# Six late gate projections per layer: one fp32 product each, or three products of rounded parts

**Profiler page.** The page is one execution under the profiler, slowest core; times in us unless marked ns, Lnnn a source line. Parts: engine busy times, 40 slices in busy tenths (PEclk is TensorE's granted clock), DMA queues, the critical chain, the costliest instruction groups (busy, mean ns, idle before and its releaser), DMA issues.

```text
span 1876.3 us, 20725 instructions
## 1 busy us (share of the span) xinstructions
PE 1798.9 (96%) x8016; PEld 1369.8 (73%) x8016; DVE 1304.4 (70%) x1240; ACT 1017.2 (54%) x943; POOL 37.6 (2%) x68
## 2 busy tenths in 40 slices
PE   7999998999899999989999999999999999999997
PEld 5755546888777555578878878778788788788786
DVE  5645445454456444568888878888788898788886
ACT  3413343434344333347767667667677677676674
POOL 1100000000001000000000000000000000000000
PEclk9999999999999999989999999999999999999999
DMA  8425216554433351369989979989899899899890
GB/s 282 153 90 179 90 45 223 180 180 140 152 132 126 125 166 45 137 250 354 377 300 366 367 277 359 351 320 369 298 357 365 308 361 364 294 362 365 306 364 27
DMA packets 202604, 464.76 MB, mean 248 GB/s; under 512 B 6765, under 2 KB 20691, under 8 KB 202504
## 3 DMA queue, kind: packets, MB, share of 16 engines
q1 hardware_dynamic: 201348, 461.71, 68.6%
q10 hardware_dynamic: 1156, 1.61, 0.3%
HBM read 462.24 MB, written 1.06 MB: 247 GB/s over the span
## 4 chain that ended last, share of the span: by engine, by line
PE 84%; DVE 7%; issue 3%; ACT 3%; DMA 1%; POOL 1%; DVEq 0%; ACTq 0%; SPq 0%
PE ps L1876 55%; PE ps L1519 7%; PE ps L1547 5%; PE ps L1807 3%; PE ps L1554 2%; ACT w_hi L854 2%; PE ps L1980 2%; PE ps L1889 1%; PE ps L1679 1%; PE ps L1636 1%; PE ps L1949 1%; PE ps L1647 1%; PE ps L1682 1%; DVE hT L1318 1%; DVE w_lo L1336 1%
## 5 line engine op out<-in xcount | busy, mean ns | idle before, releaser
L1336 DVE TENSOR_TENSOR w_lo<-arena,w_hi 128x2048 fp32r<-128x2048 f32 (+1 forms) x345 | 782.6, 2272 | 206.5 <-ACT w_hi L854 205.6
L854 ACT CAST w_hi<-arena 128x2048 fp32r<-128x2048 f32 (+1 forms) x345 | 653.8, 1896 | 264.7 <-PE ps L1876 264.7
L1876 PE MATMUL ps<-w_hi,e_hi 128*128 128x512 f32 x896 | 359.4, 401 | 6.8 <-issue 5.3
L1876 PE MATMUL ps<-w_hi,e_lo 128*128 128x512 f32 x896 | 351.8, 393 | 0.0
L1876 PE MATMUL ps<-w_lo,e_hi 128*128 128x512 f32 x896 | 241.9, 392 | 0.0
L1876 PEld LDWEIGHTS ps<-w_hi,e_hi 128*128 128x128 f32 x896 | 168.7, 188 | 45.9 <-issue 9.5
L1876 PEld LDWEIGHTS ps<-w_lo,e_hi 128*128 128x128 f32 x896 | 168.8, 188 | 37.5
L1876 PEld LDWEIGHTS ps<-w_hi,e_lo 128*128 128x128 f32 x896 | 168.7, 188 | 36.2 <-issue 1.0
L1876 PE MATMUL ps<-w_hi,a_hi 128*128 128x512 f32 x536 | 168.9, 396 | 3.2 <-DVE a_lo L1310 3.2
L1876 PE MATMUL ps<-w_hi,a_lo 128*128 128x512 f32 x536 | 167.6, 394 | 0.0
L1876 PE MATMUL ps<-w_lo,a_hi 128*128 128x512 f32 x536 | 143.1, 392 | 0.0
(11 more groups left out here) (298 smaller groups left out, 1999.4 us busy)
## 6 DMA issues: line engine op xcount, KB each, us to landing
arena<-in_moe_w_gate_dram SPq DMA_DIRECT2D x56, 2048.0 KB, 10.2
arena<-in_moe_w_up_dram SPq DMA_DIRECT2D x56, 2048.0 KB, 10.4
arena<-in_moe_w_down_dram SPq DMA_DIRECT2D x56, 2048.0 KB, 9.6
arena<-in_w_in_dram SPq DMA_DIRECT2D x20, 2048.0 KB, 9.5
arena<-in_dense_w_gate_dram SPq DMA_DIRECT2D x5, 2048.0 KB, 8.2
arena<-in_dense_w_up_dram SPq DMA_DIRECT2D x5, 2048.0 KB, 7.8
arena<-in_dense_w_down_dram SPq DMA_DIRECT2D x5, 2048.0 KB, 7.8
arena<-in_nsa_cmp_w_dram SPq DMA_DIRECT2D x4, 2048.0 KB, 8.4
```

Source lines behind the costliest of these rows:

```text
L854: nc.scalar.copy(w_hi[q % SPLIT_BUFS][:, 0:w], src[:, w * half:w * half + w]).then_inc(hi_ready, 1)
L1336: V.tensor_tensor(w_lo[q % SPLIT_BUFS][:, 0:w], src[:, w * half:w * half + w], w_hi[q % SPLIT_BUFS][:, 0:w].bitcast(F32), ALU.subtract).th ...
L1876: ins = mm(out_, lhs, rhs, start=(opening and k == 0 and n == 0), stop=(closing and k == rows - 1 and n == len(which) - 1))
```

**Old kernel.**

| what | value |
|---|---|
| time, median of 3 runs | 1874.04 us (1873.92 to 1875.36) |
| the profiled execution, span | 1876.3 us |
| PE busy over the span | 1798.9 us (96%) |
| PEld, DVE, ACT busy | 1369.8, 1304.4, 1017.2 us |
| chain that ended last: PE, DVE, ACT | 84%, 7%, 3% |
| late and chunk-7 fp32 products (L1519), share of that chain | 7% |
| job loop of layer 0: first job scores to first `y` product | 166.32 to 258.39 us |
| granted PE clock in 200 to 250 us | 1.00 |

**Reference program.**

```python
h = rmsnorm(x, mix_norm[layer])                       # (1, 256, 1024) float32
proj = h @ w_in[layer]                                # 1024 x 5560
(sb_q, sb_k, sb_v, n_q, n_kc, n_vc, n_ks, n_vs, n_kw, n_vw, n_g,
 m_cq, m_ckv, m_kr, gate_logits) = jnp.split(proj, split_points, axis=-1)
...
g = jax.nn.sigmoid(gate_logits + b_gate[layer]).reshape(B, S, 3, D)
merged = g[:, :, 0] * y_sb + g[:, :, 1] * y_nsa + g[:, :, 2] * y_mla
x = x + merged @ w_out[layer]
```

**Change tried.** The 48 late products per layer become 144 products of fp32r parts: high input by high weight, input remainder by high weight, high input by weight remainder.

- The normed input `hT` is split once per layer, after chunk 7: ACT copies it to `g_hi` (four copies of 128x512, after chunk 7's first read-out and before the stick-breaking mixer's functions), DVE writes the remainder `g_lo` over `hT` (four operations, between the compressed keys and the stick-breaking mixer's sum).
- The weights are split in 24 pieces of 128x512: ACT rounds a piece into one of eight buffers in slot 0, DVE writes the remainder over the landed weights in slots 1 to 3. Four pieces are split ahead of the loop, the others at the end of ACT's and DVE's part of a step, three steps ahead of their use.
- As slot 0 now holds the buffers until chunk 10 is done, `wo` goes to slots 1 and 2, `wout` to slots 3 and 0, and the dense chunks start at slot 1.

```diff
-LATE_UNITS = [(c, t) for c in (8, 9, 10) for t in range(NT)]
+LATE_CHUNKS = (8, 9, 10)
 LATE_STEPS = STEPS - 2
+LATE_PIECES = [(c, k) for c in LATE_CHUNKS for k in range(KD)]
+N_PIECES = len(LATE_PIECES)
+PIECE_BUFS = KD
+LATE_PRODUCTS = [[(n // NT, n % NT) for n in range(NT * N_PIECES) if n * LATE_STEPS // (NT * N_PIECES) == s]
+                 for s in range(STEPS)]
+PIECE_LEAD = 3
+PIECES_BY_STEP = [[n for n in range(N_PIECES) if n * NT * LATE_STEPS // (NT * N_PIECES) - PIECE_LEAD == s]
+                  for s in range(STEPS)]
+PIECES_BEFORE = [n for n in range(N_PIECES) if n * NT * LATE_STEPS // (NT * N_PIECES) < PIECE_LEAD]
...
-        slots += [0, 1, 2, 3] + [0, 1, 2, 3]
+        slots += [0, 1, 2, 3] + [1, 2, 3, 0]
         if L == 0:
-            slots += [m % RING for m in range(len(DENSE_CHUNKS))]
+            slots += [(m + 1) % RING for m in range(len(DENSE_CHUNKS))]
...
@@ ACT, mixers
                 projection_out(L, 7, 0)
+                for t in range(NT):
+                    for h in range(2):
+                        nc.scalar.copy(g_hi[t][h][:, :, :], hT[:, 4 * h:4 * h + 4, P * t:P * t + P]).then_inc(g_hi_ready, 1)
...
+                def piece_rounded(n):
+                    if LATE_PIECES[n][1] == 0:
+                        weights_landed(act_e, (L, "in", LATE_PIECES[n][0]))
+                    if n >= PIECE_BUFS:
+                        act_e.wait_ge(late_used, L * N_PIECES + n + 1 - PIECE_BUFS)
+                    nc.scalar.copy(late_hi[:, n % PIECE_BUFS, :], late_piece(L, n)).then_inc(late_hi_ready, 1)
+
+                bank_written(act_e, (L, "proj", 7, NT - 1))
+                for n in PIECES_BEFORE:
+                    piece_rounded(n)
                 for s in range(STEPS):
                     if s < len(JOBS):
                         job_exp(L, s)
...
                     if 0 <= s - LAG_PV < len(JOBS):
                         job_out(L, s - LAG_PV)
...
+                    for n in PIECES_BY_STEP[s]:
+                        piece_rounded(n)
@@ DVE, mixers
+                bank_read(dve, (L, "proj", 7, 0))
+                for t in range(NT):
+                    for h in range(2):
+                        v = (slice(None), slice(4 * h, 4 * h + 4), slice(P * t, P * t + P))
+                        dve.wait_ge(g_hi_ready, 4 * L + 2 * t + h + 1)
+                        V.tensor_tensor(g_lo[v], hT[v], g_hi[t][h][:, :, :].bitcast(F32), ALU.subtract).then_inc(g_lo_ready, 1)
 
                 dve.wait_ge(stick_ln, L + 1)
                 V.scalar_tensor_tensor(out=stick_tmp[:, :, :], in0=stick, scalar=0.0, in1=stick_tmp[:, :, :],
...
+                def piece_remainder(n):
+                    dve.wait_ge(late_hi_ready, L * N_PIECES + n + 1)
+                    c_, k = LATE_PIECES[n]
+                    V.tensor_tensor(late_lo[:, c_ - LATE_CHUNKS[0], k, :], late_piece(L, n),
+                                    late_hi[:, n % PIECE_BUFS, :].bitcast(F32), ALU.subtract).then_inc(late_lo_ready, 1)
+
+                for n in PIECES_BEFORE:
+                    piece_remainder(n)
                 for s in range(STEPS):
                     if s < len(JOBS):
                         job_scores(L, s)
                     if 0 <= s - 1 < len(JOBS):
                         job_scale(L, s - 1)
...
+                    for n in PIECES_BY_STEP[s]:
+                        piece_remainder(n)
@@ PE
+            def late_product(L, n, t):
+                c, k = LATE_PIECES[n]
...
+                if t == 0:
+                    pe.wait_ge(late_lo_ready, L * N_PIECES + n + 1)
+                b = ps[:, bank(key), :]
+                hi = g_hi[t][k // 4][:, k % 4, :]
+                w_hi_k = late_hi[:, n % PIECE_BUFS, :]
+                mm(b, hi, w_hi_k, start=(k == 0), stop=False)
+                mm(b, g_lo[:, k, P * t:P * t + P], w_hi_k, start=False, stop=False)
+                ins = mm(b, hi, late_lo[:, c - LATE_CHUNKS[0], k, :], start=False, stop=False)
+                if t == NT - 1:
+                    ins.then_inc(late_used, 1)
...
-                    for unit, k in late[:1]:
-                        project(L, *unit, (k,))
+                    for n, t in late[:1]:
+                        late_product(L, n, t)
                     if 0 <= s - LAG_PV < len(JOBS):
                         job_value(L, s - LAG_PV)
-                    for unit, k in late[1:]:
-                        project(L, *unit, (k,))
+                    for n, t in late[1:]:
+                        late_product(L, n, t)
```

More of the change, by code:

```diff
@@ L51 @@
 STEPS = len(JOBS) + LAG_PV
-LATE_UNITS = [(c, t) for c in (8, 9, 10) for t in range(NT)]
+LATE_CHUNKS = (8, 9, 10)
 LATE_STEPS = STEPS - 2
[L55 to L58, removed]
+LATE_PIECES = [(c, k) for c in LATE_CHUNKS for k in range(KD)]
[3 more added lines that the diff above has]
+                 for s in range(STEPS)]
+LATE_GATES = [[(LATE_PIECES[n][0], t) for n, t in products if LATE_PIECES[n][1] == KD - 1] for products in LATE_PRODUCTS]
+PIECE_LEAD = 3
+PIECES_BY_STEP = [[n for n in range(N_PIECES) if n * NT * LATE_STEPS // (NT * N_PIECES) - PIECE_LEAD == s]
+                  for s in range(STEPS)]
+PIECES_BEFORE = [n for n in range(N_PIECES) if n * NT * LATE_STEPS // (NT * N_PIECES) < PIECE_LEAD]
+assert sorted(PIECES_BEFORE + sum(PIECES_BY_STEP, [])) == list(range(N_PIECES))
 def bank_uses():
@@ L87, in bank_uses @@
         use("proj", [(L, "c1"), (L, "c1t")] + [(L, "proj", 7, t) for t in range(NT)] + [(L, "c2")])
-        use("proj", [(L, "proj", *LATE_GATES[s]) for s in sorted(LATE_GATES)])
+        use("proj", [(L, "proj", *unit) for units in LATE_GATES for unit in units])
         use("proj", [(L, "y", t, h, m) for t in range(NT) for h in range(2) for m in range(3)])
@@ L224, in trunk @@
         h_lo = m_lo
+        g_hi = [[rounded(f"g_hi{t}{h}", [P, KD // 2, P], PROJ0 + t * IN_COLS + c0) for h, c0 in ((0, SBQ), (1, NQ))]
+                for t in range(NT)]
+        g_lo = nc.alloc_sbuf_tensor_at("g_lo", [P, KD, SEQ], F32R, offset=hT_at)
+        late_hi = rounded("late_hi", [P, PIECE_BUFS, 512], 0)
+        late_lo = rounded("late_lo", [P, len(LATE_CHUNKS), KD, 512], SLOT)
         ident = sb("ident", [P, P])
@@ L318, in trunk @@
         n_hi_ready, n_lo_ready = sem("n_hi_ready"), sem("n_lo_ready")
+        g_hi_ready, g_lo_ready = sem("g_hi_ready"), sem("g_lo_ready")
+        late_hi_ready, late_lo_ready, late_used = sem("late_hi_ready"), sem("late_lo_ready"), sem("late_used")
         in_hi_ready, in_lo_ready, in_used = sem("in_hi_ready"), sem("in_lo_ready"), sem("in_used")
@@ L391, in projection_half, with late_piece @@
             return arena[:, o:o + w], w
+        def late_piece(L, n):
+            c, k = LATE_PIECES[n]
+            return slot_view(slot_of((L, "in", c)), KD, 512)[:, k, :]
         def out_half(L, j):
@@ L426, in chunk_free @@
                 elif kind == "in":
-                    bank_written(sp, (L, "proj", key[2], NT - 1))
+                    bank_written(sp, (L, "proj", max(key[2], LATE_CHUNKS[-1] if key[2] == 7 else 0), NT - 1))
                 elif kind in ("small", "w1"):
@@ L743, in mixers @@
                         job_out(L, s - LAG_PV)
-                    if s in LATE_GATES and LATE_GATES[s][1] == 0:
-                        projection_out(L, *LATE_GATES[s])
+                    for c_, t in LATE_GATES[s]:
+                        if t == 0:
+                            projection_out(L, c_, t)
+                    for n in PIECES_BY_STEP[s]:
+                        piece_rounded(n)
                 for t in range(NT):
@@ L1184, in mixers @@
                             compressed_turned(L, i)
-                    if s in LATE_GATES and LATE_GATES[s][1] == 1:
-                        projection_out(L, *LATE_GATES[s])
+                    for c_, t in LATE_GATES[s]:
+                        if t == 1:
+                            projection_out(L, c_, t)
+                    for n in PIECES_BY_STEP[s]:
+                        piece_remainder(n)
                 def output_remainder(j):
@@ L1507, in turned_norm, with project @@
                         turn_residual((L, which, t, h), t, h)
-            def project(L, c, t, ks=range(KD)):
+            def project(L, c, t):
                 c0, w = CHUNKS[c]
                 key = (L, "proj", c, t)
-                if ks[0] == 0:
-                    bank_taken_over(pe, key)
-                    weights_landed(pe, (L, "in", c))
+                bank_taken_over(pe, key)
+                weights_landed(pe, (L, "in", c))
                 wv = slot_view(slot_of((L, "in", c)), KD, w)
                 b = ps[:, bank(key), 0:w]
-                for k in ks:
+                for k in range(KD):
                     mm(b, hT[:, k, P * t:P * t + P], wv[:, k, :], start=(k == 0), stop=False)
-                if ks[-1] == KD - 1:
+                done(add_gate_bias(L, c, b), key)
+            def late_product(L, n, t):
+                c, k = LATE_PIECES[n]
```

(9 more changed lines are left out.)

**Forecast.** The prediction took PE's time in the job loop as the bound. Per layer it summed 9.1 - 2.3 - 0.7 - 2.2 = 3.9 us, for two layers 7.8 us less, giving 1866 us, range 1858 to 1875.

**Outcome.** New time over old: 1.0023, so close to no change.

The changed kernel took 1877.90 us (median of 9, 1876.26 to 1879.93), the kernel before on the same chip 1874.04 us (1871.04 to 1876.11). The ratio is 1.0023, with a 95% interval of 1.0013 to 1.0033: slower by some 4 us, where 8 us less had been forecast. The time lies outside the range of 1858 to 1875.

A forecast was written before the change was run, and what follows sets the result against it.

The forecast's parts named there:

- What bounds the loop: Layer 0's job loop: the chain runs on PE nearly without a break for 92 us, so PE's time counts there.
- the round through ACT and DVE: Job loop: exponentials, copy, piece, remainder and maximum form one round, about as long as PE's shortened step; 2.2 us per layer.
- its strongest way to slower: ACT-DVE round exceeds PE's step in most of 23 steps: 18 us more, 1884 us; slower by over 0.2% given 0.14.
- The start of the loop: Four pieces ahead of the loop hold up the first job about 2 us on DVE; PE feels 0.7 per layer.
- The saving on PE: Late products in the loop: three fp32r take 0.67 us against 0.86; 0.19 saved on each of 48, 9.1 per layer.
- The input's remainder: Four DVE operations just ahead of the chain's step at 148.46 us, PE otherwise idle: they cost 2.3 us per layer.
- The splits' cost: A piece costs 0.47 us on ACT and 0.57 on DVE, together 11 and 14 us per layer; both have room on average.
- The moved slots: Weight loads: moving them should cost nothing, as `wo` is loaded behind chunks 8 and 9, well before 258 us.

**Why the prediction was wrong.**

**What bounds the loop: right for the kernel before, and it stopped being right.** The prediction took PE's time in the loop of attention jobs (from the first job's scores to the first `y` product) as what counts. After the change PE fell to 16.4 of 20 us busy between 180 and 200 us, and the chain ran through ACT and DVE.

**The step that failed most: the round through ACT and DVE, priced at 2.2 us per layer.** The prediction named it: in each step DVE waits for the weight piece that ACT rounds behind its copy of a turned job, and takes the next job's scores only then. It was sized as if it nearly kept pace with PE. It cost 7.1 us in layer 0 and 4.1 in layer 1, by the loops with the splits in them (95.0 and 92.9 us) and without (87.9 and 88.8). The granted clock was 0.97 in both of layer 1's loops, so the 4.1 us are the round's; in layer 0 it was 0.96 against 1.00, so up to some 3.5 of the 7.1 us are the clock's. In the trace DVE stood 23.0 us of layer 0's loop in that wait, and one round took 3.94 us where PE's steps had taken 3.2 to 3.4. With DVE's remainder moved one step later, and nothing else, the wait fell to 1.3 us, layer 0's loop from 95.0 to 88.6 us, layer 1's from 92.9 to 89.4, and the ratio to the kernel before from 1.0023 to 0.9982. This is the main cause of the measured outcome: the in-step wait for ACT costs about 7.7 us of the whole time (within some 3 us), more than the 4 us by which the kernel became slower. The amount of work isn't the cause: with 20 of the 24 splits left out in each layer the loops were a further 0.7 and 0.6 us shorter only. The prediction also named this round as its strongest way to slower, as longer than PE's step in most of the 23 steps, at 18 us more for both layers. The mechanism came true, though only in part: the exponentials of 10 of the 20 jobs stood in the chain of either layer, and behind them, where the jobs' steps are longer, PE led again. With the clock's part in them, the two loops lost 4.9 and 1.9 us more than had been allowed for the round.

**The clock, which the prediction left out, has a smaller part in it.** Over the loop of layer 0 PE was granted 0.96 of full speed after the change, 0.97 with the remainder later, and 1.00 before and without pieces in the loop. In the changed kernel the 10 us from 220 on were granted 0.84, a mix of the full 2.4 and the half 1.2 GHz: PE had stood still for 1.37 us until 224.91, and from 227 to 230 us it ran at the half. Breaks of PE in other places had the same behind them: in the second profile of the kernel before PE was busy 4.0 of the 6 us from 252 on, and ran at the half from 259. The Trainium skill, TensorE: Matmul & The Clock Gate (Part 1: The HAM clock gate), has the half rate as the state of an idle engine; the trace agrees in that both of these falls came right behind pauses of PE. Not every fall has one in the rows: in the first profile of the kernel before PE ran at the half from 164 to 166 us, with no break in its busy time from 158 us on.

**The start of the loop, priced at 0.7 us per layer.** With no weight pieces at all the loops fell from 87.9 and 88.8 us (four pieces ahead of them, none inside) to 85.5 and 86.6. The start costs 2.4 us in layer 0, at the same clock; the 2.2 us of layer 1 were taken between clocks of 0.97 and 0.99 and are in part the clock's. DVE takes the first job only behind four remainders, and PE's first late product waits for them. The mechanism was right, the size three times too small.

**The saving on PE, put at 9.1 us per layer.** Three fp32r products took 0.70 us in this loop, at 0.234 us each, where the dense stage had given 0.223; against 0.86 us that is 0.16 us saved per product and 7.7 us per layer, not 9.1. PE's busy time in layer 0's loop agrees: 89.5 us before, 81.9 with all weight pieces left out. With all of them left out, the loops lay 6.6 and 6.2 us below those of before. The remaining 1 to 1.5 us fits a place where jobs' compressed probabilities are turned: PE comes there earlier and stands for copies of DVE and ACT, about 1.9 us where it stood 0.69 before. That last part is read from one place of the trace and wasn't tested by itself.

**The input's remainder, priced at 2.3 us per layer: right.** The chain shows 2.48 us, and the stretch from the compressed keys' products to the first stick-breaking sum grew from 5.15 to 7.55 us. With these operations moved into idle time of DVE the kernel gained 2.6 us alone and 3.9 us beside the later remainder, where two layers were to give 4.6. In the trace only 1.4 us came back in each layer, as POOL's operation on the norm beside them took 1.18 us where it had taken 0.19.

**The splits' cost, put at 0.47 and 0.57 us each: too low.** A rounding of 128x512 took 0.62 us on ACT and a remainder 0.69 us on DVE, since a quarter of the elements doesn't take a quarter of the time. The Trainium skill, VectorE: DVE Perf Modes (The TRN2 errata), gives (N + 151) / 0.96 ns for an fp32 addition of two tensors, 691 ns for 512 elements; the trace agrees with 690 for the remainder, a subtraction. Back to back they cost the chain less, 2.48 us for four.

**The moved slots were to cost nothing: nothing contradicts it.** The chain shows no wait for a load in or right behind the loop; the first one is that for the next stage's weights behind the `y` products, 7.84 us where it was 8.59 before.

The sum, for layer 0's loop: before 92.1; the products and what they uncover give 6.6, the start takes 2.4, the splits in the loop as the change places them take 7.1: 95.0. For layer 1: 92.8 - 6.2 + 2.2 + 4.1 = 92.9. These terms are differences of single profiles, each with its own clock in it. Forecast were 92.1 - 9.1 + 0.7 + 2.2 = 85.9 for both.

The two loops are 3.0 us longer together, and the input's remainder adds 2.4 us in each layer, 7.8 us in all, where the times show 4 (2.4 to 6.2 by the interval). The stages outside the loops make up the difference. Layer 1's stick-breaking stage, up to the first scores, took 13.5 us against 11.1 and 9.5 in the two profiles of the kernel before, with more of it at the half clock. Against that, the stretch from layer 0's first `y` product to layer 1's compressed keys took 383.9 us against 388.6 and 386.5, and that from layer 1's first `y` product to the end 1114.9 against 1120.3 and 1117.6. The same two stretches took 384.1 to 386.6 and 1114.4 to 1117.8 us in the five other kernels with the moved slots. Whether the moved slots shorten them was not tested, and the cause stays open.

**What to carry to other kernels.**

Where engines run their lists in order, an operation that two of them share inside one step of a pipeline can tie their steps together, as 0.6 and 0.7 us of work per piece did here; give the second half a lag of its own, as other parts of the job have one. A balance of busy times (DVE 6.7, ACT 5.6 of 10 us in the changed kernel) says nothing of this: follow one full round through the lists and compare its length with the bounding engine's step. And look at the first steps and the odd ones by themselves: a saving taken from one steady stretch isn't there at the start, nor where the engine was covering another's latency.

**What the runs showed that was not expected.**

- The clock differs between executions in the same place: the sixteen records of chunk 7's first tile took 9.66 us in layer 0 in one profile of the kernel before and 8.76 in the other. In layer 1 the same two profiles have 8.76 and 7.06 us. The first difference is 0.9 us, the second 1.7 us, in one place of 1876.
- In layer 1 PE worked through the stick-breaking sums (the L1740 and L1741 of before) at 0.22 us per pair of records in the kernel before and for the most part at 0.43 us in the kernel after. PE had stood longer ahead of them, as the stretch up to them had grown from 5.14 to 7.56 us. With the input's remainder moved away it was 6.12 us, and PE was at half speed for most of them too. What decides it stays open.
- POOL's first operation on the norm of the compressed keys, on 15x2 elements, took 0.19 us in every kernel in which DVE was waiting for it, and 1.17 to 1.18 us in both layers of the two kernels in which DVE worked on two remainders of 128x512 meanwhile. No run tests why.
- fp32r matmuls of 128x512 stood 0.234 us apart in the job loop and 0.223 us in the dense stage.
